# A decoder layer's first output tile: stored after the last half rows have landed, in place of right after its norm

**Trace summary.** How to read it: one execution, slowest core, us unless ns; L and a number is a source line. 1 busy time by engine, 2 the same in 40 slices (tenths; PEclk the granted TensorE clock), 3 DMA queues, 4 the chain that set the end, 5 groups by cost and what they waited for, 6 DMA issues and landing times.

```text
span 889.9 us, 9600 instructions
## 1 busy us (share of the span) xinstructions
PE 790.9 (89%) x3191; PEld 451.1 (51%) x3191; DVE 561.7 (63%) x1370; ACT 433.8 (49%) x1080; POOL 248.7 (28%) x272
## 2 busy tenths in 40 slices
PE   8999999999999999989898997989777778778786
PEld 7989987796555456444343552444222222223222
DVE  5565343223778867777766748787666766666445
ACT  5435546333245654667445445535354453535434
POOL 1000000000243343433343431634333334333330
PEclk9999999999999999999999899999999999999999
DMA  9898542073499999999999999999999999999994
GB/s 332 236 291 306 168 164 95 1 284 143 161 421 422 421 421 422 421 421 422 422 419 422 421 422 406 414 420 423 421 422 422 422 420 422 421 422 421 422 422 192
DMA packets 63745, 314.73 MB, mean 354 GB/s; under 512 B 7947, under 2 KB 12116, under 8 KB 31188
## 3 DMA queue, kind: packets, MB, share of 16 engines
q0 software_dynamic: 37296, 268.98, 72.8%
q1 hardware_dynamic: 25308, 43.61, 13.9%
q10 hardware_dynamic: 1096, 1.59, 1.2%
HBM read 311.53 MB, written 2.62 MB: 353 GB/s over the span
## 4 chain that ended last, share of the span: by engine, by line
PE 41%; DMA 39%; ACT 9%; DVE 8%; issue 3%; POOL 0%; POOLq 0%; ACTq 0%; DVEq 0%
DMA weights<-in_expert_rows,expert_idx 31%; PE y L1550 10%; PE v_bank L1550 6%; DMA mem_k<-in_expert_rows,expert_idx 4%; PE v_bank L1305 4%; PE a_bank L1315 4%; PE h_psum L1305 4%; PE v_bank L1315 3%; PE h_psum L1315 3%; DMA qkvb<-in_expert_rows,expert_idx 3%; PE a_bank L1305 3%; DVE weights L1213 2%; ACT L803 1%; DMA spare_row<-in_expert_rows,expert_idx 1%; ACT diag L812 1%
## 5 line engine op out<-in xcount | busy, mean ns | idle before, releaser
L803 ACT ACTIVATE gelu<-dots,stat 128x1 f32<-128x1 f32 x256 | 75.2, 294 | 298.8 <-DVE dots L1213 295.9
L622 POOL DMA_INDIRECT weights<-in_expert_rows,expert_idx x150 | 142.3, 949 | 246.7 <-PE y L1550 107.9
L1550 PE MATMUL v_bank<-weights,diag 128*128 128x512 f32 x304 | 148.7, 618 | 34.0 <-ACT diag L812 34.0
L1550 PE MATMUL y<-weights,diag 128*128 128x512 f32 x296 | 139.9, 610 | 13.1 <-ACT diag L812 13.1
L1213 DVE CUSTOM_DVE_ANT_0 weights<-a_bank,weights 128x1024 f32<-128x1024 f32 x76 | 93.0, 1224 | 63.3 <-DMA weights<-in_expert_rows,expert_idx 61.7
L1213 DVE CUSTOM_DVE_ANT_0 weights<-h_psum,weights 128x1024 f32<-128x1024 f32 x74 | 90.5, 1223 | 47.1 <-DMA weights<-in_expert_rows,expert_idx 46.7
L1550 PEld LDWEIGHTS v_bank<-weights,diag 128*128 128x128 f32 x304 | 53.4, 191 | 125.1 <-ACT diag L812 82.2
L812 ACT ACTIVATE diag<-ident,wgt 128x128 f32<-128x128 f32 x255 | 102.4, 401 | 8.3
L1550 PEld LDWEIGHTS y<-weights,diag 128*128 128x128 f32 x296 | 54.5, 194 | 80.2 <-issue 50.0
L807 ACT ACTIVATE wgt<-gelu,gates 128x1 f32<-128x1 f32 x256 | 75.4, 294 | 8.3
L622 POOL DMA_INDIRECT qkvb<-in_expert_rows,expert_idx x52 | 49.9, 960 | 91.9 <-PE y L1550 38.1
(11 more groups left out here) (312 smaller groups left out, 1427.9 us busy)
## 6 DMA issues: line engine op xcount, KB each, us to landing
weights<-in_w_in SPq DMA_DIRECT2D x5, 2048.0 KB, 31.7
weights<-in_w_xk SPq DMA_DIRECT2D x2, 2048.0 KB, 16.1
weights<-in_w_xv SPq DMA_DIRECT2D x2, 2048.0 KB, 10.3
weights<-in_w_out SPq DMA_DIRECT2D x2, 2048.0 KB, 8.9
weights<-in_w_xq SPq DMA_DIRECT2D x2, 2048.0 KB, 7.8
weights<-in_w_xo SPq DMA_DIRECT2D x2, 2048.0 KB, 11.2
weights<-in_expert_rows,expert_idx POOLq DMA_INDIRECT x150
weights<-in_w_in SPq DMA_DIRECT2D x2, 1024.0 KB, 8.1
```

What stands on the lines that cost most here:

```text
L622: pool.indirect_dma_start(ROWS[buffer(n)], None, expert_rows, bass.IndirectOffsetOnAxis(ap=IDX[:, H % 3, k:k + 1], axis=0))\
L803: nc.scalar.activation(gel[:, i:i + 1], dots[:, n:n + 1], ACT.Gelu, scale=rms("root_p", n // SPT)).then_inc(gelu_done, 1)
L1550: ins = nc.tensor.matmul(YP[t][:, b * BLK:(b + 1) * BLK], diag[:, i, :], ROWS[r][:, D + b * BLK:D + (b + 1) * BLK], start=False, stop=last)
```

**Old kernel.**

| what | value |
|---|---|
| time, median of 3 executions | 892.95 us (892.16 to 894.0) |
| span of the profiled execution | 889.9 us |
| TensorE busy | 790.9 us (89%) |
| VectorE busy | 561.7 us (63%) |
| ScalarE busy | 433.8 us (49%) |
| GpSimd busy | 248.7 us (28%) |
| DMA moved | 314.73 MB, mean 354 GB/s; 2.62 MB of it written to HBM |
| queue of the gathers (q0) | 268.98 MB, 72.8% of the 16 DMA engines' span |
| chain that ended last | TensorE 41%, DMA 39%, ScalarE 9%, VectorE 8%, issue 3% |

**Computes.**

```python
def reference(x, mem, ...):
    h = rmsnorm(x, norm_mix[0]);    x = x + hybrid_mixer(h, ...)
    h = rmsnorm(x, norm_xattn[0]);  x = x + memory_cross_attention(h, rmsnorm(mem, norm_mem[0]), ...)
    h = rmsnorm(x, norm_ffn[0]);    x = x + peer_ffn(h, ...)
    return rmsnorm(x, norm_final)

def peer_ffn(h, ...):        # per chunk of 128 tokens
    ...                      # eidx (128, 8, 16): the picked experts; g: softmax of their scores
    u = expert_down[eidx]                                   # 1,024 floats per token and pick
    a = gelu(einsum('cd,chkd->chk', xc, u))
    vv = expert_up[eidx]                                    # 1,024 floats per token and pick
    return einsum('chk,chkd->cd', g * a, vv)
```

**Modification.** SyncE, which issues the first tile's store once `out_ready` is 1, now also waits until `up_in[1]` is 16, that is until the `up` half of the last pick has landed. Nothing else changes: the store, its place in the queue and the wait ahead of the second store are the same.

```diff
@@ -578,6 +578,7 @@
             sp.dma_start(gfin, A["norm_final"].rearrange("(a d) -> a d", a=1).broadcast_to([P, D]))\
                 .then_inc(ld_gfin, 16)
             sp.wait_ge(out_ready, 1)
+            sp.wait_ge(up_in[1], 16)
             sp.dma_start(out[0, 0:P, :], YS[0]).then_inc(out_done, 16)
             sp.wait_ge(last_ready, 2)
             sp.dma_start(out[0, P:2 * P, :], YS[1]).then_inc(out_done, 16)
```

**Forecast.** The prediction took the kernel to be bound by its gather of expert rows where the early store goes out. It summed 892.95 - 1.35 + 0.1 = 891.7 us, with a range of 890.2 to 893.2 us.

**Outcome.** About level: a run takes 0.16% less time than it did.

The changed kernel took 891.55 us (median of 21 executions, 890.37 to 895.64) against 892.69 us for the kernel before in the same comparison (21 executions, 891.55 to 895.0). The ratio is 0.9984 with a 95% interval of 0.9976 to 0.9992: about 1.4 us faster by the ratio, by the interval between 0.7 and 2.1 us. The medians alone are 1.14 us apart.

What follows compares the result with a forecast made beforehand.

Steps and rivals of the forecast that it cites:

- The gather sets the pace, and the store only takes the engines' time.: At the early store, 583.91 us: the gather binds at about 423 GB/s; nobody waits for the store itself.
- 1.3 us of engine time, and 0.15 us more for a dip in the stream's rate beside the store.: Saving at the early store: 2.7% of 48 us on 16 engines, plus (423 - 372) GB/s x 1.2 us.
- The last rows land that much earlier, and the end comes earlier with them.: Stream saturated until about 876 us, nothing between absorbs the saving; last rows land 1.3 to 1.45 us earlier.
- The strongest rival: At the end, last picks' ScalarE and TensorE chain rules; gain lost, late store delays: 894.2 us; chance of slower 0.07.
- The late store fits into the gap behind the last bytes.: Behind the tail's end near 882.2 us: store issued near 882.3, through by about 884.5, 2.4 us ahead of the second.
- 0.1 us for the closing work beside the store.: VectorE's closing work, from 883.19 us, runs beside the late store; 0.1 us allowed as added time.

Runs made afterwards that it cites:

- the changed kernel's second trace: The changed kernel run once more without any edit, beside the other follow-up kernels: 891.07 us (median of 12), ratio to the kernel before 0.9991.

**Why the prediction was right.**

The main cause of the measured outcome: behind the first tile's norm the 16 DMA engines are the bottleneck, and the early 512 KB store took their time from the gather of expert rows. The windows view of the kernel before, from the early store to the last whole rows (the last three columns are TensorE's granted clock, the share of the DMA engines' time that is busy, and GB/s):

```profile
584.00:875.00 291.00, 234.44 (x512) 88.29 (x512) 190.27 (x457) 134.91 (x378) 107.52 (x114) 0.98 1.01 421
```

From the norm to TensorE's last products the kernel before needed 299.42 us and the changed one 298.16 and 298.11 us in two traces, which is 1.3 us less. With the first tile's store left out altogether it was 298.14 us, so the late place is as good as no store at all.

By the clock, 891.7 us had been forecast and the changed kernel took 891.55 us. Part of that closeness is luck: the forecast started from 892.95 us for the kernel before, and 21 executions put it at 892.69. The forecast change was -0.14%, the measured one -0.16% (ratio 0.9984, 0.9976 to 0.9992), so both lie within the 0.2% to which the forecast gave most of its chance.

- **The gather sets the pace, and the store only takes the engines' time.** Right. With one store among the gathers, these moved 19.73 MB in 48 us; with none 20.22 MB, and with four 18.02 MB. Each store pushed out about its own 0.52 MB. The page "DMA: Bandwidth & Descriptors" of the Trainium skill, under "Rules for kernel authors", states that DMAs issued from different engines run on the same 16 DMA engines and interleave; the rows here agree, as stores issued by SyncE took 2.7% of the engines' time beside gathers issued by GpSimd at 98.4%.

- **1.3 us of engine time, and 0.15 us more for a dip in the stream's rate beside the store.** The first term held: 1.30 us, by the stretch from norm to last products. The second was a misreading of one slice of 1.2 us at 372 GB/s (586.4 to 587.6 us). That slice holds only 0.02 of the store's 0.52 MB; the rest moved behind it. And the 12 us from 582 us on carried 5.05 MB in the kernel before, store and dip included, and 5.05 MB in the changed kernel's second trace, without the store:

```profile
DMA packets 761, 5.05 MB, mean 421 GB/s; under 512 B 81, under 2 KB 81, under 8 KB 209
...
DMA packets 691, 5.05 MB, mean 421 GB/s; under 512 B 74, under 2 KB 74, under 8 KB 74
```

  So nothing was lost beyond the store's own bytes. With three more stores in the early place the kernel went from 892.74 to 896.18 us and the stretch grew by 1.16 us a store, a little under the 1.25 us of 0.524 MB at 421 GB/s. Why it is under that, the runs don't say.

- **The last rows land that much earlier, and the end comes earlier with them.** The amount was right, and the link was named loosely. The last bytes to land are the two `up` halves, in the tail of one engine, and they don't set the end, though by little. In the changed kernel's second trace the last bytes move until 881.0 us, the last half's landing is signalled at about 881.6 us (22.7 us after its issue at 858.86), and the VectorE operation that needs it starts at 881.91, released by TensorE: 0.3 us to spare. What sets the end is the last whole row: VectorE waits for it until 876.55 us, and from there to the last products it takes 4.20 us in this trace and 4.19 in the one of before (877.83 to 882.02). The strongest rival, that the last picks' chain over ScalarE and TensorE and not the rows sets the end and the gain is lost, was thus half true. Such a chain does end the kernel, but it starts at a landing, so it passes the gain on in full.

- **The late store fits into the gap behind the last bytes.** Right in kind, a little optimistic in size. It was forecast to be issued 0.1 us after the tail's end and to be through 2.4 us ahead of the second store's issue. Measured: issued 0.6 us after the last bytes (881.0, 881.58 us), as soon as their landing was signalled, moving from 882.4 to 883.7 us, 2.0 us ahead of the second store's issue at 885.65. With four stores in that place, the second tile's had to queue, and the kernel took 892.6 us, 1.5 us more than with one (1.1 us in the traces). The same page of the Trainium skill, in its section on queues, rings and completion order, states that each DMA engine takes one ring's descriptors (its orders to move a piece) in order; the trace agrees, as five stores issued by SyncE moved back to back for 6.5 us, and the second tile's landed last, 3.7 us after its issue in place of 2.6.

- **0.1 us for the closing work beside the store.** Mis-sized: it is 0 as far as the traces tell. From TensorE's last products to the second store's issue it took 4.91 us in the kernel before, with nothing beside it, and 4.91 and 4.90 us with the late store beside it. The two terms that were wrong, 0.15 us for the dip (of which the sum took 0.05) and 0.1 us for the closing work, have opposite signs and nearly cancel, which is luck too.

**What to carry to other kernels.**

A store that nobody waits for isn't free while the DMA engines are saturated: here it cost about its bytes at the rate of the stream (1.2 to 1.3 us for 512 KB at 421 GB/s), and all of that reached the end, since the last whole row of the stream set it. Look for the gap behind the last load, between the last bytes in and the last result out; here it was about 4.7 us wide and took one 512 KB store for nothing, while four in it made the kernel 1.5 us slower (1.1 us in the traces). For effects of a tenth of a per cent, compare traces between two instructions that enclose the change instead of the whole span.

**What the runs showed that was not expected.**

The time up to the first gather varied from 233.0 to 236.8 us between six traces whose programs are the same up to there. TensorE's granted clock goes some way with it, but not all. Mean granted clock, first 50 us and next 50 us, in the windows view (the columns after the engines are clock, DMA share and GB/s): before, then the changed kernel, then the one with no first store.

```profile
0.00:50.00 50.00, 44.12 (x325) 41.62 (x326) 28.30 (x33) 23.86 (x31) 2.28 (x13) 1.00 0.89 271
50.00:100.00 50.00, 49.33 (x411) 48.02 (x411) 26.36 (x32) 24.57 (x29) 0.00 (x0) 1.00 0.86 295
```

```profile
0.00:50.00 50.00, 42.58 (x303) 39.92 (x303) 26.89 (x31) 23.26 (x30) 2.28 (x13) 0.93 0.87 264
50.00:100.00 50.00, 49.29 (x410) 47.83 (x409) 26.15 (x35) 24.76 (x28) 0.00 (x0) 1.00 0.83 283
```

```profile
0.00:50.00 50.00, 43.72 (x326) 41.16 (x327) 28.40 (x33) 23.18 (x30) 2.28 (x13) 0.97 0.88 267
50.00:100.00 50.00, 46.99 (x379) 45.58 (x379) 23.88 (x30) 23.98 (x24) 0.00 (x0) 0.97 0.81 273
```

The first gathers came at 233.15, 235.90 and 236.76 us. But the kernel with four late stores had a clock of 1.00 in both stretches and its first gather at 234.74 us, and the one with four early stores had 0.97 and 1.00, and 233.43 us. So the clock doesn't order them all, and what else moves the start was not looked into.

The tail of the gather runs at 25 GB/s for its last 3 us in the second trace of the changed kernel. That is about a sixteenth of 421 GB/s, so by this arithmetic one DMA engine is at work alone. It cost nothing here, but the last `up` half had only about 0.3 us to spare, so a tail longer by more than that would hold up the VectorE operation that waits for it; no run tried it. Why one engine falls behind stays open.
